# Projections beside attention: one list spread over all steps by their width, in place of three lists by query tile

### What is the reference?

```python
def hybrid_layer(x, c, ...):
    mod = jax.nn.silu(c) @ w_ada + b_ada
    shift_m, scale_m, gate_m, shift_f, scale_f, gate_f = jnp.split(mod, 6, axis=-1)
    h = rmsnorm(x, g_mix_pre) * (1.0 + scale_m[:, None]) + shift_m[:, None]
    z = h @ w_in
    q, k, v, fl, pu, ch, cb, cc, gl = jnp.split(z, cuts, axis=-1)
    br_a = forgetting_attention(q.reshape(heads), k.reshape(heads), v.reshape(heads), fl + b_f)
    br_b = pool_mixer(pu, w_pool, pool_scale)
    br_c = short_conv(ch, cb, cc, conv_w)
    gates = jax.nn.sigmoid(gl).reshape(b, s, N_BRANCH, d)
    merged = gates[:, :, 0] * (br_a @ wa) + gates[:, :, 1] * (br_b @ wb) + gates[:, :, 2] * (br_c @ wc)
    y = merged @ w_out
    x = x + gate_m[:, None] * rmsnorm(y, g_mix_post)
    h2 = rmsnorm(x, g_ff_pre) * (1.0 + scale_f[:, None]) + shift_f[:, None]
    y2 = jnp.square(jax.nn.relu(h2 @ w_ff1)) @ w_ff2
    return x + gate_f[:, None] * rmsnorm(y2, g_ff_post)
```

### Which lines change?

The three parts become one list over all 320 steps. The quota of a step is in proportion to 180 plus its width in queries, where before each part had an even quota over the steps of its query tiles. The order of the items, their number and all other code stay.

```diff
--- before.py
+++ after.py
@@ -146,23 +146,29 @@
 COST = {"v": 4, "k": 8, "q": 8, "p2": 8, "cum": 1, "pool": 1}
 
 
+def step_weight(n):
+
+    g, _, j = STEPS[n]
+    return 180 + 512 - max(0, j * 128 - g * TT)
+
+
 def fill_plan():
 
     quota, ends = [], []
-    for part, gs in enumerate(((0,), (1,), (2, 3))):
-        items = fill_items(part)
-        steps = sum(1 for g, _, _ in STEPS if g in gs)
-        total = sum(COST[i[0]] for i in items)
-        done, at, left = 0, 0, list(items)
-        for n in range(steps):
-            target = total * (n + 1) // steps
-            quota.append(target - done)
-            done = target
-            here = []
-            while left and at + COST[left[0][0]] <= done:
-                at += COST[left[0][0]]
-                here.append(left.pop(0))
-            ends.append(here)
+    left = [item for part in range(3) for item in fill_items(part)]
+    total = sum(COST[i[0]] for i in left)
+    whole = sum(step_weight(n) for n in range(len(STEPS)))
+    done, at, weight = 0, 0, 0
+    for n in range(len(STEPS)):
+        weight += step_weight(n)
+        target = total * weight // whole
+        quota.append(target - done)
+        done = target
+        here = []
+        while left and at + COST[left[0][0]] <= done:
+            at += COST[left[0][0]]
+            here.append(left.pop(0))
+        ends.append(here)
     return quota, ends
 
 
```

### What did one profiled run look like?

The page is one execution under the profiler, slowest core; times in us unless marked ns, Lnnn a source line. Parts: engine busy times, 40 slices in busy tenths (PEclk is TensorE's granted clock), DMA queues, the critical chain, the costliest instruction groups (busy, mean ns, idle before and its releaser), DMA issues.

```text
span 2094.1 us, 31852 instructions; the slowest of 8 cores (2091.8 to 2094.1 us)
## 1 busy us (share of the span) xinstructions
PE 2021.1 (97%) x9954; PEld 958.2 (46%) x9954; DVE 1158.9 (55%) x1737; ACT 1046.0 (50%) x1807; POOL 247.2 (12%) x470
## 2 busy tenths in 40 slices
PE   2999999999999999999999999999999999999997
PEld 1554444444444444444454544444444444444445
DVE  1577766787578400751157786666657761145215
ACT  2789994222586311552138999722237752133212
POOL 5032331000000000000022323200000000000000
PEclk9999999999999999999999999999999999999999
DMA  9402105655356344484431301334543553349333
GB/s 178 130 16 47 22 1 91 106 96 101 101 142 151 72 80 81 111 192 81 80 82 41 54 9 21 69 63 73 94 115 101 121 120 69 73 102 220 74 70 98
DMA packets 28463, 185.84 MB, mean 89 GB/s; under 512 B 3728, under 2 KB 5904, under 8 KB 9744
## 3 DMA queue, kind: packets, MB, share of 16 engines
q0 software_dynamic: 18928, 130.13, 34.5%
q1 hardware_dynamic: 9376, 53.69, 7.2%
HBM read 282.47 MB, written 25.17 MB: 147 GB/s over the span
## 4 chain that ended last, share of the span: by engine, by line
PE 87%; DVE 4%; issue 3%; ACT 3%; DMA 2%; POOL 1%; DVEq 0%; ACTq 0%; POOLq 0%
PE ps L777 21%; PE ps L788 20%; PE ps L736 15%; PE ps L697 5%; PE ps L751 5%; PE ps L712 5%; PE ps L646 5%; PE ps L766 4%; PE ps L636 3%; DMA ring<-w_v 2%; PE ps L614 2%; PE ps L562 1%; DVE Y L1313 1%; PE ps L596 1%; ACT sqx L888 0%
## 5 line engine op out<-in xcount | busy, mean ns | idle before, releaser
L777 PE MATMUL ps<-H,ring 128*128 128x512 bf16 x2048 | 446.6, 379 | 0.0
L788 PE MATMUL ps<-M,ring 128*128 128x512 bf16 x1952 | 422.9, 379 | 0.0
L1027 ACT ACTIVATE X<-ps,bias_sb 128x512 bf16<-128x512 f32 (+3 forms) x640 | 361.1, 631 | 24.1 <-PE ps L697 19.2
L736 PE MATMUL ps<-H,ring 128*128 128x512 bf16 x1536 | 364.1, 380 | 2.2 <-DVE M L1426 2.1
L777 PEld LDWEIGHTS ps<-H,ring 128*128 128x128 bf16 x2048 | 200.4, 98 | 241.6
L788 PEld LDWEIGHTS ps<-M,ring 128*128 128x128 bf16 x1952 | 191.0, 98 | 230.3
L1114 ACT ACTIVATE Y<-ps 128x512 f32<-128x512 f32 x192 | 114.2, 597 | 301.1 <-PE ps L736 301.1
L736 PEld LDWEIGHTS ps<-H,ring 128*128 128x128 bf16 x1536 | 150.4, 98 | 184.0 <-issue 4.2
L982 ACT ACTIVATE Y<-ps 128x512 f32<-128x512 f32 x97 | 57.7, 595 | 345.0 <-PE ps L788 345.0
L712 PE MATMUL ps<-X,M 128*128 128x512 bf16 (+3 forms) x640 | 221.1, 347 | 4.4 <-POOL X L1783 4.3
L1531 DVE TENSOR_TENSOR Y<-ps,Y 128x512 f32<-128x512 f32 x192 | 132.0, 690 | 99.0 <-ACT Y L1114 96.3
(11 more groups left out here) (164 smaller groups left out, 2205.9 us busy)
## 6 DMA issues: line engine op xcount, KB each, us to landing
ring<-w_tiles POOLq DMA_DIRECT2D x92, 1024.0 KB, 9.1
X<-w_ada POOLq DMA_DIRECT2D x20, 1024.0 KB, 10.0
xmix<-M SPq DMA_DIRECT2D x4, 2048.0 KB, 10.4
xff<-X SPq DMA_DIRECT2D x4, 2048.0 KB, 7.5
X<-xmix SPq DMA_DIRECT2D x4, 2048.0 KB, 14.0
Y<-xT POOLq DMA_DIRECT2D x4, 1024.0 KB, 31.3
X<-xT SPq DMA_DIRECT2D x2, 2048.0 KB, 12.3
M<-xT SPq DMA_DIRECT2D x2, 2048.0 KB, 10.0
```

The lines of the kernel that those rows point to most:

```text
L736: mm = e.matmul(out[:], lhsT=k8(s)[:, k, b * 128:(b + 1) * 128], rhs=H[:, t, k, :], start=k == 0, stop=k == KD - 1)
L777: mm = e.matmul(out[:], lhsT=k8(s)[:, k, cc * 128:(cc + 1) * 128], rhs=H[:, hf * 2 + tl, k, :], start=k == 0, stop=k == KD - 1)
L788: mm = e.matmul(out[:], lhsT=k32(s)[:, kc, :], rhs=aT(kc, tl), start=kc == 0, stop=kc == 31)
L1027: e.activation(out=PT[:, n % 8, off:TT], in_=ps[n % 3][:, off:TT], func=AF.Exp, bias=bias_sb[:, g, h, j:j + 1], scale=0.125).then_inc(bank ...
```

### What were the times without the change?

| engine | busy us | share of the span |
|---|---|---|
| TensorE matmul (PE) | 2021.1 | 97% |
| TensorE weight load (PEld) | 958.2 | 46% |
| VectorE (DVE) | 1158.9 | 55% |
| ScalarE (ACT) | 1046.0 | 50% |
| GpSimd (POOL) | 247.2 | 12% |

### Did it help?

Change in run time: +0.94%.

The changed kernel takes 2114.24 us, the kernel before 2095.47 us, both medians of ten or more runs; the ratio of undisturbed runs is 1.0094, with a 95% interval of 1.0081 to 1.0107. (The range of the runs before, up to 2434.68 us, holds disturbed executions, which the comparison leaves out.) The change makes the kernel about 19 us slower, under 1% and clear of noise. The slowest core's span goes from 2094.1 to 2112.4 us.

What follows compares the result with a forecast made beforehand. ScalarE was taken to bound tile 0 and TensorE tiles 2 and 3. Adding 14.8 us there, less 1.7, 2.5 and 1, gave about +9.5 us a layer, +19 for two on 2095: 2114 us, range 2100 to 2126.

Steps and rivals of the forecast that it cites:

- The late tiles take the matmuls at full price: Query tiles 2 and 3: 68 more matmuls at 0.218 us add 14.8 us a layer, as TensorE has no room.
- the strongest doubt: Late steps: ScalarE at 96%, not TensorE, sets them, so projections fit almost for nothing; kernel about 2085 us.
- Tile 0 gives little back: Query tile 0: 60 matmuls, 13 us, leave, but ScalarE keeps it nearly as long; at most 2.5 us shorter.
- the floor of 32.5: Query tile 0: ScalarE's exps 16.5, copies 9.5 and modulations 6.5 us, up to 32.5 us whatever the plan.
- The 2.5 us: Query tile 0: possible shortening per layer, since records show some waits of ScalarE on TensorE's backlog.
- Tile 1: Query tile 1: 8 matmuls leave, 1.7 us gained; ScalarE and TensorE about level at 41 us each.
- One microsecond of late waits that would go: Late in the sweep: 1 us of waits a layer disappears, counted against the loss.
- The clock in tile 0: Half-idle TensorE's lower clock costs little in tile 0, as ScalarE sets the pace; lasting into tile 1 would raise the time.

### Why the total was right and some of its terms were not

**The main cause.** The loss comes from matmuls that the new plan takes out of query tile 0, which ScalarE holds, and puts into tiles 2 and 3, where TensorE is full. Two runs split the change into its two parts. With the new number of projection matmuls per query tile (37, 88, 141, 192) but an even quota inside each tile, the kernel took 2114.09 us, as the change does (2114.24). With the old numbers per tile (97, 97, 111, 153) and the quota by width inside the lists, it took 2097.02 us, beside 2095.62 of the kernel before; the interval of that ratio, 0.9998 to 1.0019, holds 1. The share of the tiles is the whole loss within the noise, and the width rule inside a head is worth 1.4 us at most.

**The late tiles take the matmuls at full price: right.** "Matmul" here is a unit of the quota, 512 columns wide or two halves. The forecast gave tiles 2 and 3 68 matmuls more at 0.218 us, 14.8 us a layer (the actual quotas make it 69, 15.0 us). Between the first exp of tile 2 and the last of tile 3 layer 0 had 146.1 us and has 161.0, 14.9 more. That TensorE sets these tiles, and not ScalarE at over 90% busy, was the strongest doubt; leaving out 384 of 512 columns of the full steps' exps in tile 3 took 26.5 of 85.3 us of ScalarE's work away and moved the tile from 94.2 to 94.0 us and the kernel from 2114.24 to 2113.17.

**Tile 0 gives little back: right in size, wrong in how it was reckoned.** It was expected 2.5 us shorter and is 2.4 us shorter (31.6 to 29.2) for 60 matmuls fewer. This is the step that failed. The prediction gave ScalarE up to 32.5 us of work in the tile, and its busy time there is 26.9 us. These are its groups in tile 0 of the changed kernel, without two small ones of 0.2 us each:

```profile
L981 ACT ACTIVATE H<-sqx,mod_sb,der 128x512 bf16<-128x512 f32 x8 | 6.5, 811 | 0.4 <-DVE sqx L1299 0.4
L1033 ACT ACTIVATE X<-ps,bias_sb 128x512 bf16<-128x512 f32 x8 | 5.4, 681 | 0.0
L1033 ACT ACTIVATE X<-ps,bias_sb 128x384 bf16<-128x384 f32 x8 | 4.6, 578 | 0.0
L1033 ACT ACTIVATE X<-ps,bias_sb 128x256 bf16<-128x256 f32 x8 | 3.7, 467 | 0.1
L1054 ACT ACTIVATE xr<-ps 64x512 f32<-64x512 f32 x6 | 3.6, 592 | 0.1
L1057 ACT ACTIVATE rx<-ps 64x512 f32<-64x512 f32 x6 | 3.5, 592 | 0.1
L1033 ACT ACTIVATE X<-ps,bias_sb 128x128 bf16<-128x128 f32 x8 | 2.9, 359 | 0.0
```

Two things made 32.5 too large. First, the prediction charged 16 copies of sums and outputs to the tile, and the trace has 12 before tile 1's first exp, 2.4 us less. Second, it added up durations. The groups sum to 30.6 us, while the engine's busy time is 26.9: records of neighbouring instructions overlap, here by 3.7 us over 54 instructions, about 0.07 us each. The two small instructions give 0.4 us back. (The prediction's 0.632 us for a full exp had the overlap taken off, its prices for the other instructions had not.) A tile of 29.2 us is shorter than the floor of 32.5, which therefore can't have been one.

The 2.5 us had another source, ScalarE's waits on late logits in the kernel before. They did go, but another wait came, for VectorE, so that the close hit is in part luck:

```profile
ACT X L1027 <- PE ps L697: 2.5, 7, 1.1
```

```profile
ACT sp_t L998 <- DVE sp_t L1343: 1.5, 1, 1.5
```

The first line is the kernel before, the second the changed one. In front of the exps ScalarE now has next to no idle time: it goes from one to the next, and TensorE waits 8.2 us for it where it waited 1.0 before. With 6.8 us of ScalarE's work in tile 0 left out, the tile fell to 25.6 us and the kernel to 2105.37 us, so ScalarE does hold the tile. It gives back only 3.6 of the 6.8 us, and the trace of that run shows the next limit: the wait for VectorE has grown to 3.3 us, as VectorE first works off two reciprocals of 3.36 us together.

**TensorE's busy time hides how much fell out of tile 0.** 60 matmuls at 0.218 us are 13.1 us, yet on core 1 TensorE's busy time in the tile fell by only 9.5 us (29.5 to 20.0). A part of the difference is the clock: on core 5, which kept the full clock in this tile in both kernels, it fell by 10.5 us, from 29.27 to 18.75. This is core 5 in the kernel before:

```profile
100.10:131.50 31.40, 29.27 (x183) 16.67 (x184) 22.40 (x41) 27.78 (x54) 10.58 (x33) 1.00 0.01 2
```

The other 2.6 us fit this reading, which no run tests alone: a matmul that no other follows at once shows its whole passage. The 512-wide groups say 379 ns for one, and 446.6/2048 = 218 ns in a row. TensorE: Matmul & The Clock Gate of the Trainium skill, section Single matmul latency, gives (398 + N)/2.4 ns for one alone, 379 ns at N = 512. The profile's rows have the same number, but the profile models the ends of matmuls, so they are no check of their own. So a half-empty engine looks fuller than it is, and the quota shows better than the busy share what has left it.

**Tile 1: right way, undersized.** Expected 1.7 us shorter, measured 2.5 (45.7 to 43.2). The forecast had counted 8 matmuls fewer and the plan has 9, 2.0 us; the other half microsecond was not traced.

**One microsecond of late waits that would go: missed.** The prediction took off 1 us a layer for waits late in the sweep. TensorE's idle time in tiles 2 and 3 was 0.8 + 1.0 us and is 0 + 2.0 us. Nothing was gained there.

**Behind attention: not foreseen.** The sum put everything outside attention at nothing. 0.5 us between the attentions and 2.3 us behind the second were gained. Before, the granted clock fell to half for 3.4 us at 1347 us on six of eight cores, at the start of layer 1's gates, after some waits of TensorE:

```profile
1347.00:1351.00 4.00, 4.00 (x12) 1.50 (x11) 1.29 (x2) 2.91 (x4) 0.00 (x0) 0.57 1.00 170
```

In the changed kernel it stays up there. Core 4, one of the two that kept the full clock before, took 754.2 us from the last exp to the end, against 755.6 of core 1, so by this comparison the clock is about 1.4 of the 2.3 us; the cause of the rest stays open.

**The clock in tile 0: right that it would cost little.** The prediction expected a lower clock in a half-idle tile 0, at little cost, and let its range reach up in case it lasted into tile 1. TensorE did lose its clock, to the lower of its two levels (1.2 in place of 2.4 GHz), for 3.4 or 6.8 us around tile 0 on six cores in layer 0, and for 6.8 us on all in layer 1. This is the stretch in layer 1:

```profile
1125.90:1132.70 6.80, 6.02 (x23) 2.33 (x22) 3.23 (x7) 6.67 (x13) 2.13 (x7) 0.50 0.00 1
```

ScalarE was busy for 6.67 of the 6.80 us, so it still set the pace. Core 5 kept the full clock in layer 0:

```profile
100.50:129.30 28.80, 18.75 (x126) 10.70 (x127) 15.79 (x25) 26.85 (x54) 9.58 (x30) 1.00 0.01 2
```

Its tile 0 took 28.8 us against 29.2 at a mean clock of 0.94: 0.4 us. Tile 1 of core 1 had a granted clock of 1.00; on core 3 the low stretch reached 1 us into it, the farthest of all cores. So the reason why the range reached upward hardly came in. TensorE: Matmul & The Clock Gate of the Trainium skill, section What's actually happening, lists 1.2 GHz for an idle array and 2.4 GHz for a busy one; this trace agrees as far as its granted clock knows only full and half.

**The sum.** Forecast +19 us, measured +18.8 by the medians, and +17.8 in the span of core 1. For core 1 the terms are -2.4 - 2.5 + 14.9 = +10.0 in layer 0, +10.6 in layer 1, and -2.8 outside attention. The 1 us of waits that did not go (2 us over both layers) stands against the larger gain in tile 1 and the 2.8 us outside attention. These errors nearly cancel, which is luck; the total is better than its parts.

### What carries over to other kernels?

Filler work belongs where another engine holds the pace, however narrow the steps are: here the narrow first tile carries eight modulations and half of the copies (12 of 24) on ScalarE beside its exps. With three matmuls a step both engines were nearly full there (29.5 and 27.8 of 31.6 us), while with one TensorE idled and the late tiles paid 0.218 us for each matmul moved. Before weighting filler by the size of a step, add up each engine's busy time by stage, with everything else that the stage holds and the overlap of its records taken off, and fill up to the slower engine. (No run here tried more than three matmuls a step in tile 0.) To see who holds a stage, make one engine lighter there alone: in the last tile 26.5 us less of ScalarE gave 0.2, in the first 6.8 us less gave 3.6, and the wait that was longest then named the next limit.

### What did the runs show of the hardware?

In this kernel the granted clock of TensorE fell to half in a stage where the engine was far from idle: in tile 0 of the changed kernel its records cover 20.0 of 29.2 us, and its longest wait for an exp was 1.7 us. On core 1 it fell at 105.3 us, and on core 5 it did not, though both had done much the same since their first exp (core 1 first, then core 5):

```profile
101.20:105.30 4.10, 2.29 (x13) 0.95 (x13) 1.36 (x4) 4.10 (x8) 0.99 (x4) 1.00 0.02 4
```

```profile
100.50:105.30 4.80, 2.96 (x18) 1.37 (x18) 2.07 (x6) 4.78 (x9) 1.19 (x4) 1.00 0.02 3
```

The busy time of the stage rose with the lower clock, from 18.75 us on core 5 to 20.03 on core 1 for the same 126 matmuls, and the stage itself by 0.4 us, since ScalarE held it.

Neighbouring records of ScalarE overlap: in tile 0 of the changed kernel 54 instructions last 30.6 us one by one and cover 26.9 us.
